# New durations and landing times in the table of a list scheduler, in an eight-core decoder-layer kernel

## The chip, the cores and the metric

The kernel runs on the 8 cores of one Trainium2 chip. All cores run the same program, on different data; each works alone and nothing is exchanged. The time of a run is the device time of the slowest core, in microseconds (us). Cores 0 to 3 are one die, cores 4 to 7 the other. Engines are called PE (TensorE), ACT (ScalarE), DVE (VectorE), POOL (GpSimd) and SP (SyncE); SP and POOL only issue transfers here.

## What is computed

One layer of a hybrid decoder for 4 prompts of 4096 tokens and 128 single sample tokens (model width 1024, FFN width 2816):

```python
def trunk_layer(x, p, c0, n0, m0, buf_k, buf_v):
    x = x + FFN_RES_WEIGHT * swiglu(rms_norm(x, p['ffn1_norm']), p['ffn1_w_gate'], p['ffn1_w_up'], p['ffn1_w_down'])
    h = rms_norm(x, p['mix_norm'])
    proj = h @ p['w_in']
    ...
    y_m, (c1, n1, m1) = mlstm_mixer(q_m, k_m, v_m, o_m, i_m, f_m, p['mlstm_b_i'], p['mlstm_b_f'],
                                    p['mlstm_out_norm'], c0, n0, m0)
    ...
        y_a = swa_banded(q_a, k_a, v_a, p['swa_sinks'])
    ...
    x = x + jnp.concatenate([y_m, y_a], axis=-1) @ p['w_out']
    x = x + FFN_RES_WEIGHT * swiglu(rms_norm(x, p['ffn2_norm']), p['ffn2_w_gate'], p['ffn2_w_up'], p['ffn2_w_down'])
    return x, (new_k, new_v, c1, n1, m1)
```

`swiglu` is `(silu(x @ gate) * (x @ up)) @ down`. The mixer has an mLSTM part (a recurrence over chunks of 128 tokens, 4 heads) and attention with a window of 128 tokens (8 heads). Matrix products are in bf16 with f32 sums.

## The kernel before

**Work of a core.** Two cores share a prompt. Each runs 32 chunks of 128 tokens through the first FFN and the mixer's recurrence: chunks 0 to 15 (the first half of the prompt) in a short form that only carries the mLSTM state, chunks 16 to 31 in full; the second FFN is done for the 16 full chunks. The FFNs run in six passes p = 0 to 5 of 8 chunks (passes 0 and 5 take the 16 sample tokens as a ninth, short chunk): 0 to 3 are the first FFN, 4 and 5 the second. The mixer of the chunks of pass p runs interleaved with the FFN of pass p+1 and later.

**A pass.** Each chunk i is normalised (`fs` on ACT: a pass over 1024 columns and two tiny ones, L1193 to L1197; `fn` on DVE, L1498) and turned by PE (`ft`, 8 transposes, L845), and ACT copies it out of PSUM (L1202). Then come the 22 column blocks j in four groups of 4, 6, 6 and 6, for each token tile the gate product `g` (8 matmuls, L857), on ACT three activations (L1213, L1215, L1217; in pass 0 one, L1211), on DVE a product, the up product `u` (L865), and a DVE product. After each group PE does the down product `dn` for each chunk and each half of the columns (4 or 6 matmuls, L877) and DVE adds it to the rows (L1522). At the end of a pass each finished chunk is stored (`xst`, L687), and the next pass's chunk is loaded into a slot that such a store has freed (`xl`, L632; 10 slots). The mixer loads the stored chunk again (`ml`, L700, two buffers), normalises it (`hn`, ACT L1243 to L1247, DVE L1552) and turns it (`hT`, PE L890); its other stages hang on that. In the attention part, for each of four head pairs, `sc` (scores, L1022 to L1026), `P` (two exponentials on ACT, L1393), `PT` (transposes, L1034) and `pv` (L1043) follow one another.

**The sample tokens** have stages of their own (`s_...`), of the lowest rank, which run beside pass 1: states are loaded, updated and stored (`s_cin`, `s_C` on DVE L1874 and L1880, `s_cout`), then the cached keys are loaded (`s_kl`, after the last state store has landed, since they share memory) and turned on PE (`s_KT`, L1124), and attention ends in `s_OT` (L1155, L1156) and a copy (`s_yTs`, L1468). Only then can the eight blocks of the output weights be loaded (`stage` 8 to 15, L649, three buffers) and copied to bf16 on ACT (`fold` 8 to 15, L1230 and L1232).

**What sets the order.** Nothing is decided on the chip. `plan()` declares every stage with `put(engine, name, us, *first, rank, reader, lands)`: its engine, its estimated duration, the stages it needs, and for a transfer how long it takes to land. `Plan.run` then plays this through in time. An engine that is free takes, among the stages that are ready (all it needs has ended, plus `LATENCY` of the other engine), on PE the one of lowest rank, on the others the one that was ready first. PE's mixer stages have ranks 1.00 to 1.31, by chunk, the FFN's matmuls rank 9, the sample's rank 5. A PE stage also needs one of the 8 PSUM banks, at most 4 for the FFN and 4 for the rest; the bank is given back when its reader has ended. The result is one fixed list for each engine, and a bank for each PE stage. The program executes these lists in order: an instruction whose semaphores are not there holds up all that stands behind it on its engine, on SP the transfers too. The waits themselves come from the dependencies and not from the estimates, so the estimates can move a stage but not break it.

```python
                for ready, key in able[e]:
                    if ready > self.now or (e == 'PE' and not room[key[1][0] in self.FFN]):
                        continue
                    order = self.stages[key][2] if e == 'PE' else (self.stages[key][2][0] == 5, ready)
                    if best is None or order < best[0]:
                        best = (order, ready, key)
```

## Time and profile before

| | |
|---|---|
| time, median of 3 runs | 2192.5 us |
| lowest and highest run | 2144.9 and 2413.6 us |
| the profiled execution | 2143.4 us |
| its span, slowest core (2) | 2141.5 us |
| spans of the cores | 2120.6 to 2141.5 us |
| busy, of the span | PE 92%, DVE 57%, ACT 48%, POOL 7% |
| mean granted PE clock, core 2 | 0.981 |

The profiled execution lies beside the lowest of the three runs. The spread of the three is not the kernel's: in some executions the cores of a die are granted a lower clock, and they take longer. Busy times of PE are modelled, and some matmul records are missing, so a group of 72 matmuls may be shown as 70. In a line of the timeline, the number in brackets is the idle time of the engine before it, and what ended that time. A granted clock of 1.00 is PE's 2.4 GHz level, 0.50 its 1.2 GHz level; a window between them holds some of each.

### The profile page before, as it was taken

How to read it: one execution, taken by the hardware profiler on the slowest of the kernel's cores; microseconds unless marked ns; L12 is line 12 of the kernel's file. 1: busy time of each engine (PE TensorE's matmuls, PEld its weight loads, DVE VectorE, ACT ScalarE, POOL GpSimd, SP SyncE). 2: the span in 40 equal slices, each digit the busy share in tenths (PEclk: the TensorE clock that was granted, in tenths of full speed). 3: DMA queues.
4: the chain of work that ended last, by engine and by line, in shares of the span. 5: the costliest groups of instructions: out<-in, count | busy, mean ns of one | idle time of the engine just before them, and what ended most of it. 6: DMA issues, size and time to landing. Idle time of an engine off the chain costs nothing.

```text
span 2141.5 us, 43896 instructions; the slowest of 8 cores (2120.6 to 2141.5 us)
## 1 busy us (share of the span) xinstructions
PE 1979.3 (92%) x12260; PEld 1061.7 (50%) x12441; DVE 1212.8 (57%) x2863; ACT 1020.9 (48%) x2068; POOL 141.9 (7%) x271
## 2 busy tenths in 40 slices
...
DMA packets 85760, 212.73 MB, mean 99 GB/s; under 512 B 9076, under 2 KB 30872, under 8 KB 84472
## 3 DMA queue, kind: packets, MB, share of 16 engines
...
q14 instruction: 120, 0.98, 0.2%
...
## 4 chain that ended last, share of the span: by engine, by line
PE 69%; DVE 12%; DMA 6%; ACT 6%; issue 5%; DVEq 1%; ACTq 0%; SPq 0%; POOL 0%; POOLq 0%
PE ps L877 18%; PE ps L857 17%; PE ps L865 16%; PE ps L825 7%; PE ps L1060 3%; DMA x<-sb_xr 1%; DVE sb_sg L1478 1%; DVE sb_mix L1478 1%; PE ps L831 1%; DVE sb_actb L1478 1%; DMA sb_xm<-x 1%; PE ps L931 1%; DVE sb_xr L1522 1%; DVE sb_scal L1478 1%; DMA sb_xr<-xa 1%
## 5 line engine op out<-in xcount | busy, mean ns | idle before, releaser
L857 PE MATMUL ps<-sb_hT,sb_wgu 128*128 128x512 bf16 (+2 forms) x2427 | 509.9, 352 | 22.7 <-ACT sb_hT L1202 8.1
L865 PE MATMUL ps<-sb_hT,sb_wgu 128*128 128x512 bf16 (+2 forms) x2412 | 508.1, 352 | 7.8 <-DVE sb_actb L1478 2.2
L877 PE MATMUL ps<-sb_wd,sb_actb 128*128 128x512 bf16 (+1 forms) x2141 | 494.6, 384 | 8.3 <-ACT sb_sg L1211 2.1
L857 PEld LDWEIGHTS ps<-sb_hT,sb_wgu 128*128 128x128 bf16 x2464 | 236.0, 98 | 233.4 <-issue 32.3
L865 PEld LDWEIGHTS ps<-sb_hT,sb_wgu 128*128 128x128 bf16 x2464 | 238.1, 99 | 214.1 <-issue 11.6
L1213 ACT ACTIVATE sb_sg<-ps 128x512 f32<-128x512 f32 (+2 forms) x242 | 135.4, 559 | 436.7 <-PE ps L857 313.3
L877 PEld LDWEIGHTS ps<-sb_wd,sb_actb 128*128 128x128 bf16 (+1 forms) x2200 | 211.7, 99 | 259.5 <-issue 27.7
L1522 DVE SCALAR_TENSOR_TENSOR sb_xr<-ps,sb_xr 128x512 f32<-128x512 f32 x384 | 260.1, 688 | 134.7 <-PE ps L877 133.8
L1478 DVE TENSOR_TENSOR sb_sg<-sb_sg,ps 128x512 f32<-128x512 f32 (+2 forms) x242 | 154.6, 639 | 242.7 <-ACT sb_sg L1217 239.2
L1478 DVE TENSOR_TENSOR sb_actb<-sb_sg,ps 128x512 bf16<-128x512 f32 (+2 forms) x308 | 188.5, 613 | 176.0 <-PE ps L865 138.8
L825 PE MATMUL ps<-sb_win,sb_mix 128*128 128x512 bf16 (+1 forms) x874 | 192.8, 364 | 4.0 <-issue 0.9
L1217 ACT ACTIVATE sb_sg<-sb_sg 128x512 f32<-128x512 f32 (+2 forms) x242 | 143.6, 593 | 23.3 <-ACT sb_sg L1215 1.5
L1215 ACT ACTIVATE sb_sg<-sb_sg 128x512 f32<-128x512 f32 (+2 forms) x242 | 143.6, 594 | 22.5 <-ACT sb_sg L1213 0.4
L797 POOL DMA_DIRECT2D sb_wgu<-wgu x132 | 70.3, 532 | 1159.6 <-PE ps L865 880.5
L825 PEld LDWEIGHTS ps<-sb_win,sb_mix 128*128 128x128 bf16 x904 | 83.2, 98 | 84.1 <-issue 3.7
L806 POOL DMA_DIRECT2D sb_wd<-wd x132 | 70.0, 531 | 792.5 <-PE ps L877 475.5
L1211 ACT ACTIVATE sb_sg<-ps 128x352 f32<-128x352 f32 (+1 forms) x66 | 30.0, 459 | 155.1 <-PE ps L857 155.1
L1498 DVE SCALAR_TENSOR_TENSOR sb_hn<-sb_xr,sb_statF,sb_gain 128x1024 bf16<-128x1024 f32 x48 | 61.5, 1280 | 45.2 <-ACT sb_statF L1197 41.1
L1243 ACT ACTIVATE sb_mix<-sb_xm 128x1024 bf16<-128x1024 f32 x32 | 33.8, 1058 | 76.4 <-DMA sb_xm<-x 55.9
L845 PE MATMUL ps<-sb_identb,sb_hn 128*128 128x128 bf16 (+1 forms) x400 | 32.3, 230 | 38.4 <-DVE sb_hn L1498 28.9
L1393 ACT ACTIVATE sb_mix<-ps,sb_scal 128x256 bf16<-128x256 f32 x128 | 64.3, 551 | 0.1
L1193 ACT ACTIVATE sb_hn<-sb_xr 128x1024 bf16<-128x1024 f32 x48 | 50.8, 1058 | 25.2 <-DMA sb_xr<-x 17.6
...
## 6 DMA issues: line engine op xcount, KB each, us to landing
sb_wgu<-wgu POOLq DMA_DIRECT2D x132, 512.0 KB, 5.7
...
x<-sb_xr SPq DMA_DIRECT2D x32, 512.0 KB, 6.7
sb_xm<-x SPq DMA_DIRECT2D x32, 512.0 KB, 5.4
...
sb_xr<-xa SPq DMA_DIRECT2D x16, 512.0 KB, 15.4
sb_xr<-xb SPq DMA_DIRECT2D x16, 512.0 KB, 5.7
x<-sb_xm SPq DMA_DIRECT2D x16, 512.0 KB, 2.9
```

The lines of the kernel that those rows point to most:

```text
L797: e.dma_start(out=wgu[:, n % RING].rearrange("p g c n -> p (g c n)"), in_=(wgu1_d if p < 4 else wgu2_d)[j]).then_inc(d_wgu[n % RING].sem, 16)
L806: e.dma_start(out=wdv[:, jl, :], in_=(wd1_d if p < 4 else wd2_d)[j * 128:(j + 1) * 128, :]).then_inc(d_wd[jl].sem, 16)
L825: m = e.matmul(psb[bk][:, 0:n], hTr[:, dc, :], winv[:, dc, c0:c0 + n], start=dc == 0, stop=dc == 7)
L857: m = e.matmul(ps[:, 0:w], wgu[:, n % RING, 0, dc, :], hTv[:, dc, t0:t0 + w], start=dc == 0, stop=dc == 7)
L865: m = e.matmul(ps[:, 0:w], wgu[:, n % RING, 1, dc, :], hTv[:, dc, t0:t0 + w], start=dc == 0, stop=dc == 7)
L877: m = e.matmul(ps[0:nt, :], actv[:, jl, i * 128:i * 128 + nt], wdv[:, jl, half * 512:(half + 1) * 512], start=jl == 0, stop=jl == nj - 1)
L1213: e.activation(sg[:, s2, 0:w], ps[:, 0:w], AF.Exp, scale=-1.0).then_inc(*act.up())
L1215: e.activation(sg[:, s2, 0:w], sg[:, s2, 0:w], AF.Ln, bias=1.0).then_inc(*act.up())
L1217: e.activation(sg[:, s2, 0:w], sg[:, s2, 0:w], AF.Exp, scale=-1.0).then_inc(*act.up('sg', p, j, t_))
L1393: a = e.activation(Pb[:, g_, :], pb[:, g_ * 256:(g_ + 1) * 256], AF.Exp, bias=negm[:, hd:hd + 1], scale=rq[:, hd:hd + 1])
L1478: return e.tensor_tensor(*a)
L1522: e.scalar_tensor_tensor(xh, ps[0:rows(i), :], 0.5, xh, ALU.mult, ALU.add).then_inc(*dve.up('acc', p, gi, i, half))
```

## The change

Only numbers in the scheduler's table change: durations of stages, the landing times of two kinds of transfers, and the latency from ACT and DVE to another engine (0.10 to 0.18). Stages, dependencies, ranks and banks' rules stay. What stands in the table of other transfers (the sample's, the output weights' 5.0) and of `s_OT` (2.5) stays too. The core of the diff:

```diff
-    LATENCY = dict(PE=0.25, ACT=0.1, DVE=0.1, SP=0.0, POOL=0.0)
+    LATENCY = dict(PE=0.25, ACT=0.18, DVE=0.18, SP=0.0, POOL=0.0)
...
-            put('DVE', ('fn', p, i), 1.35, ('ACT', ('fs', p, i)), p == 4 and ('SP', ('gain2',)))
+            put('DVE', ('fn', p, i), 1.28, ('ACT', ('fs', p, i)), p == 4 and ('SP', ('gain2',)))
...
-            put('ACT', ('ft', p, i), 1.05, ('PE', ('ft', p, i)))
+            put('ACT', ('ft', p, i), 1.02, ('PE', ('ft', p, i)))
...
-                    put('SP', ('xst', p, i), 0.1, ('DVE', ('dn', p, 3, i, 0)), ('DVE', ('dn', p, 3, i, 1)), lands=4.0)
+                    put('SP', ('xst', p, i), 0.1, ('DVE', ('dn', p, 3, i, 0)), ('DVE', ('dn', p, 3, i, 1)), lands=6.8)
...
-        m('SP', 'ml', 0.1, ('SP', ('xst', p, i)), c >= 2 and (dve('hn', c - 2) if c < 18 else ('SP', ('mst', c - 2))), lands=4.5)
-        m('ACT', 'hn', 1.9, ('SP', ('ml', c)), has(pe('hT', c - 1)), c == 0 and dve('mixbeg'))
+        m('SP', 'ml', 0.1, ('SP', ('xst', p, i)), c >= 2 and (dve('hn', c - 2) if c < 18 else ('SP', ('mst', c - 2))), lands=5.5)
+        m('ACT', 'hn', 1.83, ('SP', ('ml', c)), has(pe('hT', c - 1)), c == 0 and dve('mixbeg'))
...
-            s('ACT', 'P', 1.4, dve('sc', c, hp))
+            s('ACT', 'P', 1.12, dve('sc', c, hp))
```

Most other durations move by less than 0.15; larger are, on ACT, `D` (1.6 to 1.14) and `ka` (1.6 to 1.21), and on DVE `upd` (1.6 to 1.12) and `ybm` (1.5 to 1.14). In `dn` each DVE addition goes from 0.8 to 0.69. The lists of PE, DVE, ACT and SP change; POOL's (the weight loads) does not. The same stages stand in them. Up to the end of pass 0, PE's list is the same but for the banks.

**Place 1, PE at the end of pass 0.** The list behind the last `g` and `u` (L865) of pass 0. L877 is `dn`, 6 matmuls for each half of a chunk; L845 is `ft` of pass 1, L890 `hT`, L898 the mixer's gate product, L825 its k and v. Before:

```order
L877 MATMUL ps<-sb_wd,sb_actb 128x512 x72
L890 MATMUL ps<-sb_identb,sb_mix 128x128 x8
L877 MATMUL ps<-sb_wd,sb_actb 128x512 x12
L845 MATMUL ps<-sb_identb,sb_hn 128x128 x8
L898 MATMUL ps<-sb_mix,sb_win 4x128 x16
L845 MATMUL ps<-sb_identb,sb_hn 128x128 x8
L825 MATMUL ps<-sb_win,sb_mix 128x512 x16
```

Of the change:

```order
L877 MATMUL ps<-sb_wd,sb_actb 128x512 x90
L845 MATMUL ps<-sb_identb,sb_hn 128x128 x8
L877 MATMUL ps<-sb_wd,sb_actb 128x512 x6
L890 MATMUL ps<-sb_identb,sb_mix 128x128 x8
L877 MATMUL ps<-sb_wd,sb_actb 16x512 x6
L845 MATMUL ps<-sb_identb,sb_hn 128x128 x8
L877 MATMUL ps<-sb_wd,sb_actb 16x512 x6
L845 MATMUL ps<-sb_identb,sb_hn 128x128 x8
L898 MATMUL ps<-sb_mix,sb_win 4x128 x16
```

The first `hT` stood behind 12 half chunks of `dn` and now stands behind 16 and an `ft`, and that `ft` is now the first stage that needs something new, behind 15. The ends of passes 1, 2 and 3 are alike (before: `hT` behind 13, 12 and 12 halves; now the `ft` behind 15 and `hT` behind 16 and that `ft` in all three). At the end of pass 4, which has no mixer behind it, the first `ft` moves from behind 13 halves to behind 15. On SP, the third store of a pass moves ahead of the first `xl` and `ml` at each of these five places, and at the end of pass 1 the last of the output weights' loads moves ahead of the first store.

**Place 2, PE at the sample's cached keys, in pass 1.** L1124 is `s_KT` (4 transposes each), L1108 the sum of squares and L1113 and L1118 small products of the sample's, L857 and L865 are `g` and `u`. Before:

```order
L857 MATMUL ps<-sb_hT,sb_wgu 128x512 x8
L1108 MATMUL ps<-sb_mix,sb_onesf 128x64
L865 MATMUL ps<-sb_hT,sb_wgu 128x512 x8
L857 MATMUL ps<-sb_hT,sb_wgu 128x512 x8
L865 MATMUL ps<-sb_hT,sb_wgu 128x512 x8
L857 MATMUL ps<-sb_hT,sb_wgu 128x512 x8
L1113 MATMUL ps<-sb_identb,sb_wout 128x16 x4
L1124 MATMUL ps<-sb_identf,sb_wout 128x128 x8
```

Of the change (L1104 is the last product of the state update):

```order
L1104 MATMUL ps<-sb_wout,sb_onesb 128x512
L857 MATMUL ps<-sb_hT,sb_wgu 128x512 x8
L865 MATMUL ps<-sb_hT,sb_wgu 128x512 x8
L857 MATMUL ps<-sb_hT,sb_wgu 128x512 x8
L865 MATMUL ps<-sb_hT,sb_wgu 128x512 x8
L877 MATMUL ps<-sb_wd,sb_actb 128x512 x18
L1108 MATMUL ps<-sb_mix,sb_onesf 128x64
L877 MATMUL ps<-sb_wd,sb_actb 128x512 x30
L1124 MATMUL ps<-sb_identf,sb_wout 128x128 x8
```

The whole chain stands earlier: `s_KT` was in the fourth group's `g` and `u`, and is now in the third group's `dn`, where DVE reaches the last state update before that group's first `dn`.

**Place 3, ACT at the output weights, end of pass 1.** L1230 and L1232 are the eight `fold`s, L1213 to L1217 the three activations of one `g`. Before, the folds stand behind the last but one `g` and then together:

```order
L1213 ACTIVATE sb_sg<-ps 128x512
L1215 ACTIVATE sb_sg<-sb_sg 128x512
L1217 ACTIVATE sb_sg<-sb_sg 128x512
L1230 ACTIVATE sb_wout<-sb_mix,sb_gonc 128x1024 x2
L1213 ACTIVATE sb_sg<-ps 128x512
L1215 ACTIVATE sb_sg<-sb_sg 128x512
L1217 ACTIVATE sb_sg<-sb_sg 128x512
L1230 ACTIVATE sb_wout<-sb_mix,sb_gonc 128x1024 x2
L1232 ACTIVATE sb_wout<-sb_mix 128x1024 x4
```

Of the change:

```order
L1230 ACTIVATE sb_wout<-sb_mix,sb_gonc 128x1024 x2
L1213 ACTIVATE sb_sg<-ps 128x512
L1215 ACTIVATE sb_sg<-sb_sg 128x512
L1217 ACTIVATE sb_sg<-sb_sg 128x512
L1230 ACTIVATE sb_wout<-sb_mix,sb_gonc 128x1024
L1213 ACTIVATE sb_sg<-ps 128x512
L1215 ACTIVATE sb_sg<-sb_sg 128x512
L1217 ACTIVATE sb_sg<-sb_sg 128x512
L1230 ACTIVATE sb_wout<-sb_mix,sb_gonc 128x1024
```

and so on: with the sample's chain earlier, six `g`s (blocks 18 to 21) now stand between folds.

## Rows read from the trace of the kernel before

**Rows 1.** The page, part 1: busy time, share, instructions of each engine.

```profile
PE 1979.3 (92%) x12260; PEld 1061.7 (50%) x12441; DVE 1212.8 (57%) x2863; ACT 1020.9 (48%) x2068; POOL 141.9 (7%) x271
```

**Rows 2.** Waits of PE: what waited for what: us in total, times, longest.

```profile
PE ps L890 <- DVE sb_mix L1552: 27.2, 7, 7.1
PE ps L1034 <- ACT sb_mix L1393: 11.6, 8, 3.7
```

**Rows 3.** Timeline of PE at four passes' ends: start, us, instructions, [idle before].

```profile
280.54 15.49 PE L877 MATMUL ps<-sb_wd,sb_actb 128*128 128x512 bf16 x70
...
301.69 1.01 PE L890 MATMUL ps<-sb_identb,sb_mix 128*128 128x128 bf16 x8 [5.66 <-DVE sb_mix L1552]
...
654.96 1.01 PE L890 MATMUL ps<-sb_identb,sb_mix 128*128 128x128 bf16 x8 [7.07 <-DVE sb_mix L1552]
...
952.70 1.01 PE L890 MATMUL ps<-sb_identb,sb_mix 128*128 128x128 bf16 x8 [5.47 <-DVE sb_mix L1552]
...
1416.07 1.01 PE L890 MATMUL ps<-sb_identb,sb_mix 128*128 128x128 bf16 x8 [3.89 <-DVE sb_mix L1552]
```

**Rows 4.** Timeline of SP and ACT at the end of pass 0.

```profile
290.79 0.37 SPq L700 DMA_DIRECT2D sb_xm<-x  x1
...
297.47 1.06 ACT L1243 ACTIVATE sb_mix<-sb_xm 128x1024 bf16<-128x1024 f32 x1 [17.52 <-DMA sb_xm<-x]
...
298.69 1.28 ACT L1245 ACT_TABLE_LOAD   x1
```

**Rows 5.** The page, part 6: issues, KB each, median us to landing.

```profile
x<-sb_xr SPq DMA_DIRECT2D x32, 512.0 KB, 6.7
sb_xm<-x SPq DMA_DIRECT2D x32, 512.0 KB, 5.4
...
sC<-sb_wout SPq DMA_DIRECT2D x8, 512.0 KB, 5.6
sb_mix<-wout SPq DMA_DIRECT2D x8, 512.0 KB, 7.2
```

**Rows 6.** Windows: length, busy PE, PEld, DVE, ACT, POOL, then clock, DMA share, GB/s.

```profile
296.00:310.00 14.00, 8.29 (x59) 4.80 (x60) 6.38 (x8) 11.19 (x22) 0.00 (x0) 0.76 1.00 370
...
645.00:662.00 17.00, 9.71 (x53) 5.01 (x53) 6.29 (x8) 10.74 (x21) 0.00 (x0) 0.70 0.88 294
...
584.00:592.00 8.00, 7.50 (x29) 4.10 (x30) 0.85 (x2) 1.78 (x3) 0.53 (x1) 0.68 0.28 72
```

**Rows 7.** A window of 2 us inside the first of rows 6.

```profile
298.00:300.00 2.00, 0.00 (x0) 0.00 (x0) 0.00 (x0) 1.91 (x4) 0.00 (x0) 0.74 0.98 320
```

**Rows 8.** Windows of the full mixer chunks (two), and of pass 4's end.

```profile
972.00:1296.00 324.00, 298.74 (x2177) 167.88 (x2213) 210.91 (x618) 200.08 (x458) 14.35 (x28) 0.99 0.29 66
1458.00:1782.00 324.00, 299.64 (x2167) 166.33 (x2205) 215.11 (x641) 198.71 (x450) 13.78 (x26) 0.99 0.27 59
1877.00:1905.00 28.00, 18.96 (x142) 11.20 (x141) 15.72 (x19) 21.29 (x45) 2.13 (x4) 0.97 0.73 208
```

**Rows 9.** Timeline at the cached keys: last state update, key load, transposes.

```profile
564.66 1.13 DVE L1880 SCALAR_TENSOR_TENSOR sb_wout<-ps,sb_mix,sb_wout 128x128 f32<-128x128 f32 x4 [0.18 <-DVE sb_wout L1874]
...
580.29 6.60 SPq L760 DMA_DIRECT2D sb_wout<-cK  x2
...
584.50 1.94 PE L1124 MATMUL ps<-sb_identf,sb_wout 128*128 128x128 f32 x8 [8.43 <-DMA sb_wout<-cK]
```

**Rows 10.** Timeline at `s_OT`: its first matmul, weight loads, first two folds.

```profile
612.44 0.16 PE L1155 MATMUL ps<-sb_mix,sb_wout 128*128 128x4 bf16 x1
...
620.38 16.54 SPq L649 DMA_DIRECT2D sb_mix<-wout  x7
...
628.16 2.39 ACT L1230 ACTIVATE sb_wout<-sb_mix,sb_gonc 128x1024 bf16<-128x1024 f32 x2
```

**Rows 11.** The page, part 5: one of `g`'s three activations; `P`'s exponentials.

```profile
L1213 ACT ACTIVATE sb_sg<-ps 128x512 f32<-128x512 f32 (+2 forms) x242 | 135.4, 559 | 436.7 <-PE ps L857 313.3
...
L1393 ACT ACTIVATE sb_mix<-ps,sb_scal 128x256 bf16<-128x256 f32 x128 | 64.3, 551 | 0.1
```

More of the change, by code:

```diff
@@ L255, in mixer @@
-        m('DVE', 'gate', 2.6, act('gate', c), c == 16 and ('SP', ('bi',)))
-        m('PE', 'k', 1.75, act('hT', c), has(pe('upd', c - 1)), was(pe('sm', c - 1)), was(pe('kT', c - 1)), reader='ACT')
-        m('ACT', 'k', 0.65, pe('k', c))
-        m('PE', 'v', 1.75, act('hT', c), was(pe('num', c - 1)), has(dve('vw', c - 1)), reader='DVE')
-        m('DVE', 'v', 0.7, pe('v', c))
-        m('PE', 'scal', 1.2, dve('gate', c), reader='DVE')
+        m('ACT', 'gate', 0.76, pe('gate', c), has(dve('gate', c - 1)), c == 16 and dve('rebase'))
@@ L261, in mixer @@
+        m('DVE', 'gate', 2.4, act('gate', c), c == 16 and ('SP', ('bi',)))
+        m('PE', 'k', 1.87, act('hT', c), has(pe('upd', c - 1)), was(pe('sm', c - 1)), was(pe('kT', c - 1)), reader='ACT')
+        m('ACT', 'k', 0.6, pe('k', c))
+        m('PE', 'v', 1.87, act('hT', c), was(pe('num', c - 1)), has(dve('vw', c - 1)), reader='DVE')
+        m('DVE', 'v', 0.69, pe('v', c))
+        m('PE', 'scal', 1.23, dve('gate', c), reader='DVE')
         m('DVE', 'scal', 1.0, pe('scal', c), c > 17 and dve('sm', c - 2), c > 1 and dve('upd', c - 2), c > 17 and dve('qC', c - 2), c == 16 and dve('rebase'))
-        m('ACT', 'scal2', 0.3, dve('scal', c))
+        m('ACT', 'scal2', 0.21, dve('scal', c))
@@ L271, in mixer @@
+            m('ACT', 'kaT', 0.27, pe('kaT', c))
         if full:
-            m('PE', 'q', 2.0, act('hT', c), *[was(pe(n, c - 1)) for n in ('S', 'qC', 'sm')], reader='ACT')
-            m('ACT', 'q', 0.65, pe('q', c), c == 16 and act('fold', 15))
-            m('PE', 'kT', 0.35, act('k', c), was(pe('S', c - 1)), reader='ACT')
+            m('PE', 'q', 1.95, act('hT', c), *[was(pe(n, c - 1)) for n in ('S', 'qC', 'sm')], reader='ACT')
+            m('ACT', 'q', 0.6, pe('q', c), c == 16 and act('fold', 15))
@@ L275, in mixer @@
+            m('PE', 'kT', 0.39, act('k', c), was(pe('S', c - 1)), reader='ACT')
             m('ACT', 'kT', 0.6, pe('kT', c), c == 16 and act('fold', 15))
-            m('PE', 'D', 1.4, dve('gate', c), dve('scal', c), was(dve('S', c - 1)), was(dve('rms1', c - 1)), reader='ACT')
-            m('ACT', 'D', 1.6, pe('D', c), c == 16 and act('fold', 15))
-            m('PE', 'qa', 1.75, act('hT', c), was(pe('qaT', c - 1)), was(act('qa2', c - 1)), reader='DVE')
-            m('ACT', 'qa', 1.25, pe('qa', c), c == 16 and act('fold', 15))
@@ L280, in mixer @@
-            m('DVE', 'qa', 0.75, act('qa', c))
-            m('ACT', 'qa2', 0.65, dve('qa', c), *[was(dve('sc', c - 1, hp)) for hp in range(4)], *[was(act('P', c - 1, hp)) for hp in range(4)])
-            m('PE', 'qaT', 0.35, act('qa', c), *[was(pe('sc', c - 1, hp)) for hp in range(4)], reader='ACT')
-            m('ACT', 'qaT', 0.6, pe('qaT', c))
-            m('PE', 'S', 0.35, act('kT', c), act('q', c), act('D', c), was(pe('num', c - 1)), was(pe('sm', c - 1)), reader='DVE')
+            m('PE', 'D', 1.46, dve('gate', c), dve('scal', c), was(dve('S', c - 1)), was(dve('rms1', c - 1)), reader='ACT')
@@ new lines, in mixer @@
+            m('ACT', 'D', 1.14, pe('D', c), c == 16 and act('fold', 15))
+            m('PE', 'qa', 1.87, act('hT', c), was(pe('qaT', c - 1)), was(act('qa2', c - 1)), reader='DVE')
+            m('ACT', 'qa', 1.27, pe('qa', c), c == 16 and act('fold', 15))
+            m('DVE', 'qa', 0.69, act('qa', c))
+            m('ACT', 'qa2', 0.6, dve('qa', c), *[was(dve('sc', c - 1, hp)) for hp in range(4)], *[was(act('P', c - 1, hp)) for hp in range(4)])
+            m('PE', 'qaT', 0.39, act('qa', c), *[was(pe('sc', c - 1, hp)) for hp in range(4)], reader='ACT')
```

68 lines of the change are left out of this document (34 added, 34 removed).

## The prediction, made before the changed kernel ran

> **What bounds the kernel now.** I read first the busy times on the page [rows 1]: PE works 1979.3 of 2141.5 us, so 162.2 us is all that an order can win, apart from what the clock costs. No stage is added, removed or resized, so PE's work is the same afterwards, and the term to work out is its idle time. The start and all of pass 0 but its end run in the same PE order, and POOL's list does not change, so I leave those alone. Then the waits of PE [rows 2]: the longest are of two kinds, `hT` (L890) for its normalised rows, 27.2 us in 7 waits, and `PT` (L1034) for `P`, 11.6 us in 8. The timeline shows where the first kind is [rows 3]: 5.66, 7.07, 5.47 and 3.89 us, 22.1 together, each at the end of a pass. The windows [rows 8] show the rest: in the two stretches with full mixer chunks PE idles 25.3 and 24.4 us, mostly in pieces under a microsecond. At the end of pass 4 it idles 9.0 of 28 us.
>
> Why the four waits exist shows on SP and ACT [rows 4]: the mixer's load is issued at 290.79, after the store has landed, and ACT starts on it at 297.47, while PE had run out of the 12 half chunks put ahead of `hT`. The table had 4.0 us for the store and 4.5 for the load; the page has 6.7 and 5.4 [rows 5]. The clock adds to it: in the 14 us around the first wait the granted clock is 0.76 [rows 6], so 6.7 us were at 1.2 GHz, and since the fall lies at about 299 [rows 7] and PE resumes at 301.69, some 60% of that was work at half speed. The second place has 10.2 us of it (17 us at 0.70); for the other two I take the first's 6.7. Together 30.3 us, 60% of it at half speed: 9.1 us. So the four places cost 22.1 + 9.1 = 31.2 us.
>
> **The change, part by part.** *Ends of passes 0 to 3.* A `dn` half costs PE 1.29 us (15.49 / 12) [rows 3]. At the end of pass 0 `ft`, now the first in need of a load, stands behind 15 halves: PE is there at 280.5 + 15 x 1.29 = 299.9. Its rows come no sooner than the mixer's did, at 297.5; ACT then needs 3.1 (1.83 of the new table and the activation table's load of 1.28 [rows 4]), DVE 1.28 of the new table, the handovers 0.3: 302.2. So PE idles 2.3 there. `hT` follows a half later and finds its rows. But behind it the halves are used up, and ACT owes, for each chunk pair, two normalisations of 1.83 and two copies of 1.02 (the new table's values): the mixer's gate product must wait for ACT's copy, at about 1 us in pass 0 (two short halves are left as cover) and 3 us in passes 1 to 3. I get 3.1, 5.2, 5.2 and 3.6 us for the four places (the last has its load 1.6 us earlier in its pass), 17.1 in pieces under 3 us, which I take not to cost clock. Gain 31.2 - 17.1 = **14 us**. Bounds: all 31 if ACT keeps up; nothing if it is the same wait at another stage.
>
> *End of pass 4.* SP no longer holds the third store behind a load that waits for the first store's landing, so the later loads of the pass come 1 to 4 us sooner; of 9.0 us idle I take **4** (bounds 0 and 9).
>
> *Cached keys.* PE waits 8.43 us for the load, and of the 8 us from 584 on the clock is 0.68 [rows 6, 9], 5.1 us at 1.2 GHz, nearly all after PE resumes: 2.3 us. The store of the last state was ready at 565.8, the keys' load was issued only at 580.3. In the new order DVE does that update some 6 us after its last product, not 14, and the store takes 5.6 [rows 5] if the six down-weight loads of the next group are not beside it as they were, the keys 4.2 more: about 16.5 us. PE has four `g` and `u` of 8 matmuls at 0.22 (15.49 / 70 [rows 3]), eight halves and a small product in between: 17.6. Gain 8.4 + 2.3 less 1 for the thin margin: **10 us** (bounds 3, if the store lands as late as before, and 11).
>
> *Folds.* Here the change costs. From `s_OT`'s first matmul at 612.44 to the weight loads at 620.38 are 7.9 us [rows 10], some 7 of them `s_OT`'s against 2.5 in the table, and the first fold ran 7.8 us after the loads' issue, median 7.2 [rows 5] against 5.0 in the table. Before, the folds stood where ACT had nothing else. Now `g`s stand behind them: a `g` takes 2.0 us of ACT (three passes of 0.6, [rows 11]), a fold 1.2 (2.39 for two, [rows 10]), of the 3.5 us that PE needs for a tile's `g` and `u`. Going through the list with loads of 7 us, ACT falls 3 to 5 us behind PE, and the banks let PE run on for about 2.5: **4.5 us** lost (bounds 0, with loads of 5, and 8, with loads of 8 to 9).
>
> *Full mixer chunks.* The `PT` waits (11.6) and the 5.1 us of `hT` waits that are not at a pass's end [rows 2] have the same root, a mixer load that the table has too short, and it gets 1.0 us more. With the clock after two of them, some 2 us, 18.7; half of it is **9 us**. The 33 us in small pieces I leave alone: they come from which stage is behind which on ACT and DVE, and the new lists are as much shuffled as corrected. Bounds: 30 gained, 20 lost.
>
> Sum, against the profiled execution: 2143.4 - 14 - 4 - 10 + 4.5 - 9 = 2110.9, say **2110 us** (-1.6%). The lowest of the three runs, 2144.9, agrees with the profiled one; the median of 2192.5 is a disturbed run and I don't reckon from it.
>
> **Two rules of the Trainium skill.** Row first: around the first wait the 16 DMA engines are full, share 1.00 at 370 GB/s [rows 6], and the change puts a third store of 512 KB ahead of the two loads that PE waits for. By the row that is 1.4 us later at each of five places if the store wholly precedes them. The Trainium skill, "DMA: Bandwidth & Descriptors", section "Issuing engines are not separate DMA queues", says that transfers of all engines run on the same 16 DMA engines and interleave; by it POOL's loads would be in the same race, and the delay would be less than the whole 1.4 each.
> Second: I price idle pieces under 3 us without a clock loss, as the stretches of rows 8 have 0.99 with 25 us idle. The Trainium skill, "TensorE: Matmul & The Clock Gate", section "A second HAM failure mode: psum-queue depth-cycling", says that frequent micro-idles between groups of matmuls can make the clock swing between its two levels; by that rule the 17 us left at the passes' ends could keep their 9 us of clock loss, and the sum would be 2119.
>
> **Rivals.**
> *Most stalls go* (the short pieces were errors of the table too): passes' ends -23, pass 4's -6, keys -10, folds 0, mixer -20: 2143.4 - 59 = 2084. For it: the new numbers lie beside the page's. Against: `s_OT` and the output weights' loads, where they are furthest off, are left as they were, and at the passes' ends ACT has the work that it had.
> *New waits eat it*: the third store takes 5 x 1.4 = 7 of the gain, the folds cost 8, the mixer gives nothing: 2143.4 - 14 + 7 - 4 - 10 + 8 = 2130. The same time would come if the clock kept its loss and the mixer gained nothing. That the change does nothing at all, 2143, goes with this case; against it, the lists differ just where the long waits are.
> *Slower*: the old durations were too long on ACT and DVE (`P` 1.40 against two exponentials of 0.55 [rows 11]) and this was slack: a stage was put behind others that PE could do meanwhile. With 16 chunks, 4 head pairs and 3 handovers each, 192 waits are cut finer. If PE now waits 0.17 us more at each (33 / 192), the gain is gone; at 0.28, what `P` was shortened by, it loses 54 and the time is 2143.4 - 33 + 54 = 2164. Against: the latency goes up by 0.08, and PE takes the other group's matmuls when the list has any.
>
> **Numbers.** 2110 and its own surroundings (2098 to 2125): 0.47. Most stalls go: 0.20. New waits or nothing: 0.25. Slower: 0.08. The range reaches to the middle of the two neighbours: 2082 to 2145, with about 0.2 outside. About 2% is what a measurement of this kernel can tell from no change; faster by over 2% is below 2100.5: the case of 2084 and the lower edge of the first, and a bit more for the unknown mixer term, 0.30. Slower by over 2% is above 2186, 0.04. The rest, 0.66, within.
>
> **What would show it.** On the page PE's busy time stays at 1979 within 10 us and the span falls by some 33. No `hT` wait of over 3 us at a pass's end, but an `ft` (L845) wait of 1 to 3 us and a gate product (L898) wait of 1 to 3; the 14 us windows there at a clock above 0.9. `s_KT` without a wait of over 2 us. ACT waits for output weights between `g`s of blocks 18 to 20, and PE waits of 1 to 2 us beside them, 4 to 5 together. The windows of full mixer chunks with some 40 us idle in place of 50. Wrong is the forecast if single waits of over 3 us stand at new places in the mixer, if the small pieces shrink or grow by over 15 us, or if the pass ends keep their low clock.

## The result and the profile after

The changed kernel is slower: 2193.9 us (median of 4 runs, 2187.3 to 2215.8), and against the kernel before the ratio is 1.022, with a 95% interval of [1.016, 1.028]. The ratios here and below leave out executions that a lower clock of one die had slowed, so of the kernel before two are left, 2144.9 and 2156.1 us. The profiled execution took 2187.3 us, its spans are 2165.5 to 2185.5 us: +44 where -33 was forecast, outside the range of 2082 to 2145.

The page after, parts 1 and 6 (against [rows 1, 5]):

```profile
PE 2012.9 (92%) x12441; PEld 1063.5 (49%) x12441; DVE 1216.1 (56%) x2863; ACT 1021.7 (47%) x2068; POOL 141.6 (6%) x271
...
x<-sb_xr SPq DMA_DIRECT2D x32, 512.0 KB, 8.5
sb_xm<-x SPq DMA_DIRECT2D x32, 512.0 KB, 4.5
...
sb_xr<-xb SPq DMA_DIRECT2D x16, 512.0 KB, 10.6
```

PE's 1979.3 in [rows 1] lacks 181 matmul records, so the two busy times must not be compared (the cores of the kernel before with all records have 1987 to 1998 us). I look at cores with all records. The windows below are cut where DVE starts the first addition (L1522) of the last group of passes 0, 2 and 4; so the first is "passes 1 and 2" (short mixer chunks and the sample beside them, with the ends of passes 0 and 1), the second "passes 3 and 4" (full chunks, with the ends of passes 2 and 3). They hold the same 3485 and 5927 matmuls in both kernels. Before, core 5 (length, PE busy, clock, DMA share, GB/s):

```profile
281.52:935.03 653.51, 618.76 (x3485) 0.97 0.52 116
935.03:1862.93 927.90, 873.71 (x5927) 0.99 0.35 78
```

After, core 3:

```profile
281.66:966.19 684.53, 631.71 (x3485) 0.97 0.50 110
966.19:1905.59 939.40, 876.54 (x5927) 0.99 0.35 78
```

Passes 1 and 2 cost 31.0 us more: 18.1 of it idle time (34.8 to 52.8), 12.9 the same matmuls taking longer. Passes 3 and 4 cost 11.5: 8.7 idle, 2.8 the same matmuls taking longer. The rest of the program is the same within 4 us. The waits of PE after, on the page's core, which is core 3 (what waited for what: us, times, longest; against [rows 2]):

```profile
PE ps L845 <- DVE sb_hn L1498: 42.2, 14, 18.9
PE ps L857 <- ACT sb_hT L1202: 12.0, 6, 4.3
PE ps L898 <- ACT sb_mix L1254: 9.9, 5, 4.0
PE ps L877 <- DVE sb_xr L1522: 7.2, 7, 2.0
...
PE ps L994 <- ACT sb_sg L1215: 4.2, 4, 1.1
```

The wait of 18.9 us belongs to the kernel's start; before it was 18.1. The long `PT` and `hT` waits (L1034, L890) have left the top of the list; what stands there, apart from the start, are waits of 1 to 4 us, most of them at stages that waited less before or not at all.

**The ends of the passes.** PE's timeline after, at the four places of [rows 3]:

```profile
302.32 0.61 PE L845 MATMUL ps<-sb_identb,sb_hn 128*128 128x128 bf16 x8 [2.64 <-ACT sb_scal L1247]
...
310.83 0.61 PE L845 MATMUL ps<-sb_identb,sb_hn 128*128 128x128 bf16 x8 [1.13 <-DVE sb_hn L1498]
...
679.19 1.01 PE L845 MATMUL ps<-sb_identb,sb_hn 128*128 128x128 bf16 x8 [3.23 <-DVE sb_hn L1498]
682.47 1.86 PE L898 MATMUL ps<-sb_mix,sb_win 128*4 128x128 bf16 x16 [2.27 <-ACT sb_mix L1254]
...
989.48 0.61 PE L845 MATMUL ps<-sb_identb,sb_hn 128*128 128x128 bf16 x8 [1.97 <-DVE sb_hn L1498]
994.06 1.86 PE L898 MATMUL ps<-sb_mix,sb_win 128*4 128x128 bf16 x16 [3.98 <-ACT sb_mix L1254]
...
1456.49 1.01 PE L845 MATMUL ps<-sb_identb,sb_hn 128*128 128x128 bf16 x8 [2.55 <-DVE sb_hn L1498]
1460.49 1.87 PE L898 MATMUL ps<-sb_mix,sb_win 128*4 128x128 bf16 x16 [2.99 <-ACT sb_mix L1254]
```

And the windows around them, one at the cached keys, and the end of pass 4 (last):

```profile
297.00:311.00 14.00, 10.23 (x59) 0.88 1.03 333
676.00:690.00 14.00, 8.54 (x47) 0.63 1.02 287
577.00:591.00 14.00, 13.37 (x68) 1.00 0.31 89
990.00:1004.00 14.00, 10.03 (x65) 0.76 0.98 266
1453.00:1467.00 14.00, 8.46 (x62) 0.76 1.06 341
...
1924.00:1952.00 28.00, 19.09 (x132) 0.82 0.48 146
```

The waits are those foretold (`ft` at 302.32; 302.2 was worked out), except that the second one of pass 0 is another `ft`'s and not the gate product's. But they add up to 20.8 us, and the clock did not come back: 0.88, 0.63, 0.76 and 0.76 mean 3.4 + 10.4 + 6.7 + 6.7 = 27.2 us at 1.2 GHz (14 x 2 x (1 - clock)). Priced as for [rows 6] (60% of it work at half speed, an estimate) that is 8.2 us. So the four places cost 29.0 us where they cost 31.2. Counted from the trace's clock records and matmuls, PE worked 19.4 us at 1.2 GHz at the four places and 20.1 before, so the loss is 9.7 us for 10.1: the gain is again 2 us.

**Pass 1.** DVE's waits for transfers between 281 and 660 us; before there is none (`sC` are the sample's states, L1478 with `sb_wout` is a product of their update):

```profile
DVE sb_wout L1478 <- DMA sb_wout<-sC: 8.5, 2, 5.6
```

DVE and then PE there:

```profile
450.37 0.69 DVE L1478 TENSOR_TENSOR sb_wout<-sb_wout,ps 128x512 f32<-128x512 f32 x1 [5.59 <-DMA sb_wout<-sC]
451.16 0.69 DVE L1867 TENSOR_REDUCE sb_mix<-sb_wout 128x4 f32<-128x512 f32 x1
451.76 0.68 DVE L1478 TENSOR_TENSOR sb_sg<-sb_sg,ps 128x512 f32<-128x512 f32 x1
```

```profile
451.20 1.89 PE L865 MATMUL ps<-sb_hT,sb_wgu 128*128 128x512 bf16 x8 [2.29 <-DVE sb_wout L1478]
...
533.28 1.89 PE L857 MATMUL ps<-sb_hT,sb_wgu 128*128 128x512 bf16 x8 [2.66 <-DVE sb_wout L1478]
```

The sample's state update stands ahead of the FFN's product on DVE and its load is not there yet, so the FFN stands too; of the 8.5 us some 5 reach PE (2.29 and 2.66). The table has 6.0 us for that load, and the change left it. The longest waits of PE between 281 and 660 us, the first `ft` (2.6) left out:

```profile
PE ps L929 <- DVE sb_sc L1602: 3.7, 1, 3.7
PE ps L1099 <- DVE sb_wout L1880: 3.6, 3, 1.5
PE ps L857 <- DVE sb_wout L1478: 2.7, 1, 2.7
...
PE ps L865 <- DVE sb_wout L1478: 2.5, 2, 2.3
PE ps L1104 <- DVE sb_wout L1880: 2.1, 2, 1.1
```

L1099 and L1104 are the sample's products, which wait for the state update (L1880): 5.7 us, before 1.2.

### The profile page after: what moved, and what is told of

Same layout as the page of the kernel before. It is cut to its first block, busy times and chain, and to the rows that moved or that the text cites. A ratio compares the mean times of both kernels' runs of the same rounds, so it can differ in the third digit from the quotient of the medians.

```text
span 2185.5 us, 44077 instructions; the slowest of 8 cores (2165.5 to 2185.5 us)
## 1 busy us (share of the span) xinstructions
PE 2012.9 (92%) x12441; PEld 1063.5 (49%) x12441; DVE 1216.1 (56%) x2863; ACT 1021.7 (47%) x2068; POOL 141.6 (6%) x271
## 4 chain that ended last, share of the span: by engine, by line
PE 67%; DVE 12%; ACT 7%; DMA 6%; issue 6%; DVEq 1%; SPq 0%; ACTq 0%; POOL 0%; POOLq 0%
PE ps L857 18%; PE ps L877 16%; PE ps L865 16%; PE ps L825 6%; PE ps L1060 3%; DVE sb_xr L1522 2%; DMA sb_xr<-xa 1%; DMA sb_xr<-xb 1%; ACT sb_hn L1193 1%; DMA x<-sb_xr 1%; DVE sb_scal L1478 1%; PE ps L898 1%; PE ps L931 1%; DVE sb_scal L1728 1%; DMA sb_wout<-sC 1%
## 5 line engine op out<-in xcount | busy, mean ns | idle before, releaser
L857 PE MATMUL ps<-sb_hT,sb_wgu 128*128 128x512 bf16 (+2 forms) x2464 | 519.9, 355 | 26.8 <-ACT sb_hT L1202 12.0
L865 PE MATMUL ps<-sb_hT,sb_wgu 128*128 128x512 bf16 (+2 forms) x2464 | 519.8, 355 | 7.2 <-DVE sb_sg L1478 3.1
L877 PE MATMUL ps<-sb_wd,sb_actb 128*128 128x512 bf16 (+1 forms) x2200 | 494.4, 381 | 11.8 <-DVE sb_xr L1522 7.2
L857 PEld LDWEIGHTS ps<-sb_hT,sb_wgu 128*128 128x128 bf16 x2464 | 237.1, 99 | 247.2 <-issue 44.9
L1213 ACT ACTIVATE sb_sg<-ps 128x512 f32<-128x512 f32 (+2 forms) x242 | 135.2, 559 | 458.5 <-PE ps L857 371.6
L865 PEld LDWEIGHTS ps<-sb_hT,sb_wgu 128*128 128x128 bf16 x2464 | 238.3, 99 | 223.6 <-issue 20.7
L877 PEld LDWEIGHTS ps<-sb_wd,sb_actb 128*128 128x128 bf16 (+1 forms) x2200 | 209.3, 97 | 267.8 <-issue 29.2
L1522 DVE SCALAR_TENSOR_TENSOR sb_xr<-ps,sb_xr 128x512 f32<-128x512 f32 x384 | 261.1, 689 | 126.3 <-PE ps L877 123.7
L1478 DVE TENSOR_TENSOR sb_sg<-sb_sg,ps 128x512 f32<-128x512 f32 (+2 forms) x242 | 154.6, 639 | 270.7 <-ACT sb_sg L1217 270.7
L1478 DVE TENSOR_TENSOR sb_actb<-sb_sg,ps 128x512 bf16<-128x512 f32 (+2 forms) x308 | 188.6, 613 | 179.3 <-PE ps L865 134.0
L825 PE MATMUL ps<-sb_win,sb_mix 128*128 128x512 bf16 (+1 forms) x904 | 204.0, 374 | 6.4 <-ACT sb_mix L1272 1.7
L1217 ACT ACTIVATE sb_sg<-sb_sg 128x512 f32<-128x512 f32 (+2 forms) x242 | 143.3, 592 | 23.0 <-ACT sb_sg L1215 1.1
L1215 ACT ACTIVATE sb_sg<-sb_sg 128x512 f32<-128x512 f32 (+2 forms) x242 | 143.3, 592 | 22.7 <-ACT sb_sg L1213 0.7
L825 PEld LDWEIGHTS ps<-sb_win,sb_mix 128*128 128x128 bf16 x904 | 84.7, 100 | 97.2 <-issue 22.7
L1193 ACT ACTIVATE sb_hn<-sb_xr 128x1024 bf16<-128x1024 f32 x48 | 50.7, 1057 | 105.8 <-DMA sb_xr<-xb 36.2
L845 PE MATMUL ps<-sb_identb,sb_hn 128*128 128x128 bf16 (+1 forms) x400 | 34.5, 240 | 51.4 <-DVE sb_hn L1498 42.2
L845 PEld LDWEIGHTS ps<-sb_identb,sb_hn 128*128 128x128 bf16 (+1 forms) x400 | 28.0, 108 | 61.8 <-issue 58.6
## 6 DMA issues: line engine op xcount, KB each, us to landing
sb_xr<-xb SPq DMA_DIRECT2D x16, 512.0 KB, 10.6
```

The costliest lines, as they stand in the source:

```text
L825: m = e.matmul(psb[bk][:, 0:n], hTr[:, dc, :], winv[:, dc, c0:c0 + n], start=dc == 0, stop=dc == 7)
L857: m = e.matmul(ps[:, 0:w], wgu[:, n % RING, 0, dc, :], hTv[:, dc, t0:t0 + w], start=dc == 0, stop=dc == 7)
L865: m = e.matmul(ps[:, 0:w], wgu[:, n % RING, 1, dc, :], hTv[:, dc, t0:t0 + w], start=dc == 0, stop=dc == 7)
L877: m = e.matmul(ps[0:nt, :], actv[:, jl, i * 128:i * 128 + nt], wdv[:, jl, half * 512:(half + 1) * 512], start=jl == 0, stop=jl == nj - 1)
L1193: e.activation(hn[0:nt, i % 2, :], xrow(p, i), AF.Square, accum_out=ss).then_inc(*act.up())
L1213: e.activation(sg[:, s2, 0:w], ps[:, 0:w], AF.Exp, scale=-1.0).then_inc(*act.up())
```

## The experiments

Each kernel was timed beside the kernel before. "Passes 1 and 2" and "passes 3 and 4" are the windows above, in us, as the median of the eight cores of the profiled execution (before: 652.5, cores 649 to 656, and 926.0, cores 919 to 929; changed: 681.4, cores 677 to 687, and 938.8, cores 934 to 941).

| kernel | ratio to before, interval | passes 1, 2 | passes 3, 4 |
|---|---|---|---|
| changed | 1.022 [1.016, 1.028] | 681.4 | 938.8 |
| e1_landings | 1.006 [0.999, 1.013] | 666.8 | 915.7 |
| e2_no_landings | 1.017 [1.007, 1.026] | 662.9 | 939.0 |
| e3_actdve | 1.010 [1.006, 1.014] | 660.4 | 930.9 |
| e4_pe | 1.003 [0.999, 1.006] | 669.5 | 907.4 |
| e5_sample_times | 1.020 [1.019, 1.022] | 679.5 | 939.3 |
| e6_old_actdve | 1.003 [1.002, 1.005] | 665.7 | 919.7 |
| e7_old_mixer_actdve | 1.004 [1.002, 1.006] | 673.1 | 913.6 |
| e8_latency | 0.993 [0.991, 0.996] | 668.9 | 895.1 |
| e9_full_008 | 0.993 [0.991, 0.994] | 652.8 | 905.3 |
| e10_full_025 | 0.990 [0.988, 0.992] | 654.7 | 898.1 |
| e11_full_minus | 0.997 [0.996, 0.999] | 652.2 | 918.4 |
| e12_after_full_025 | 1.021 [1.019, 1.022] | 683.3 | 935.1 |
| e13_full_new | 1.005 [1.003, 1.007] | 652.0 | 935.0 |
| e14_full_P | 1.000 [0.998, 1.001] | 652.2 | 923.4 |
| e15_full_four | 1.001 [1.000, 1.003] | 652.8 | 925.2 |
| e18_full_plus001 | 0.997 [0.995, 0.998] | 652.2 | 916.1 |
| e16_full_longer | **0.983 [0.981, 0.985]** | 652.4 | **884.6** |
| e17_short_new | 1.003 [1.002, 1.005] | 663.4 | 921.5 |

**The parts of the change.** Landing times alone:

```diff
-  put('SP', ('xst', p, i), ..., lands=4.0)
+  put('SP', ('xst', p, i), ..., lands=6.8)
-  m('SP', 'ml', 0.1, ..., lands=4.5)
+  m('SP', 'ml', 0.1, ..., lands=5.5)
```

> The kernel before with only the two landing times of the change (the store of a pass's result 4.0 to 6.8, the mixer's load 4.5 to 5.5); 58 other numbers stay old. Theory L (the landing times hold the loss: stages are put later than they need be, and SP's list moves): slower than before by 25 to 45 us. Theory D (the durations of ACT and DVE hold it, the landings are the good part of the change): faster by 10 to 25 us, since the waits of 5.66, 7.07, 5.47 and 3.89 us at the ends of the passes go. Theory R (each new set of numbers deals a new list, and the list before was a good deal): slower by 5 to 30, with new waits in pass 1 at other places than in the changed kernel.

All but them, the changed kernel with

```diff
-  ('xst', p, i), ..., lands=6.8)
+  ('xst', p, i), ..., lands=4.0)
-  'ml', ..., lands=5.5)
+  'ml', ..., lands=4.5)
```

> The changed kernel with the two landing times put back to 4.0 and 4.5; all other numbers new. Theory L: within 10 us of the kernel before. Theory D: as slow as the changed kernel or slower, +40 to +60 against before, with the long waits at the ends of the passes back. Theory R: somewhere between +10 and +45, not the difference of the changed kernel less that of e1_landings.

The durations of ACT and DVE and the latency alone:

```diff
-    LATENCY = dict(PE=0.25, ACT=0.1, DVE=0.1, SP=0.0, POOL=0.0)
+    LATENCY = dict(PE=0.25, ACT=0.18, DVE=0.18, SP=0.0, POOL=0.0)
-            s('ACT', 'P', 1.4, dve('sc', c, hp))
+            s('ACT', 'P', 1.12, dve('sc', c, hp))
...
```

> The kernel before with the new durations of ScalarE and VectorE stages and the new handover latency of 0.18 alone (33 lines); TensorE's durations and the landing times stay old. Theory D (the old ones were too long and that was slack): slower than before by 30 to 50 us, most of it in pieces under 2 us. Theory L: within 10 us of before. Theory R: slower by 5 to 30.

TensorE's durations alone:

```diff
-    gu_us = lambda p, t: 8 * (tiles(p)[t][1] / 2400 + 0.004)
+    gu_us = lambda p, t: 8 * (tiles(p)[t][1] / 2400 + 0.003)
-        m('PE', 'k', 1.75, ...)
+        m('PE', 'k', 1.87, ...)
...
```

> The kernel before with TensorE's new durations alone (25 lines, among them 0.05 us more for each half of a down product and 0.008 us less for each gate or up product). Theories L and D: within 5 us of before, since none of their causes is in it. Theory R: slower by 5 to 30 us all the same, because the order is dealt anew.

L (the landing times hold the loss) is out: the landings alone cost 0.6%, 13 us, and not clearly that (the interval reaches below 1), where 25 to 45 were expected. D (the durations of ACT and DVE hold it) had the landings alone as a gain of 10 to 25 us, and e3_actdve at 30 to 50 us slower, where 1.0% is 22. The ranges of R (every new set of numbers deals a new list, and the one before was a good deal) hold the totals of e1 and e3; e4_pe is not clear of no change, and e2_no_landings has just the changed kernel's loss less that of e1 (1.7% for 2.2 - 0.6), which R had excluded. The windows say more. Passes 3 and 4 follow D: slow in the two kernels that have the new ACT and DVE numbers, quicker than before in the two that have not. Passes 1 and 2 follow R: all four are 8 to 17 us slower than before, whatever was edited.

**The sample's own numbers**, in the changed kernel:

```diff
-            SP(6.0, ('s_cin', bt), ...)
+            SP(10.0, ('s_cin', bt), ...)
-            SP(4.0, ('s_cout', bt), ...)
+            SP(5.6, ('s_cout', bt), ...)
-            SP(5.0, ('s_kl', h), ...)
+            SP(7.0, ('s_kl', h), ...)
-            SP(5.0, ('s_vl', h), ...)
+            SP(7.0, ('s_vl', h), ...)
-        PE(2.5, ('s_OT',), ...)
+        PE(7.0, ('s_OT',), ...)
-            SP(5.0, ('stage', k), ...)
+            SP(7.2, ('stage', k), ...)
```

> The changed kernel with the sample's own numbers, which the change had left, set to what the trace has or more: the load of a state 6.0 to 10.0, its store 4.0 to 5.6, the loads of cached keys and values 5.0 to 7.0, the output weights' load 5.0 to 7.2, the product s_OT 2.5 to 7.0. Theory Q (the uncorrected state loads make VectorE, whose queue is in order, stand for a load while its work for the FFN waits behind; 8.5 us of such waits in pass 1, none in the kernel before): pass 1 from its start to its last group gets 10 to 16 us shorter, the whole 10 to 20 us. Theory R (each set of numbers is a new deal): pass 1 changes by up to 12 us either way, and the other passes too.

Pass 1 alone became 6.3 us shorter (370.8 to 364.5), pass 2 became 6.6 longer (309.8 to 316.4): nothing is gained, as R allows and Q (the state loads hold pass 1 up, with 10 to 20 us to win) does not. DVE still waits there, now once:

```profile
DVE sb_wout L1478 <- DMA sb_wout<-sC: 6.4, 1, 6.4
```

Q names a real wait, but putting its number right in the table did not take it away.

**Which of the ACT and DVE numbers.** All of them put back in the changed kernel (22 ACT and 10 DVE lines, and the latency), and then only the mixer's, such as

```diff
-            s('ACT', 'P', 1.12, dve('sc', c, hp))
+            s('ACT', 'P', 1.4, dve('sc', c, hp))
-            m('ACT', 'D', 1.14, pe('D', c), c == 16 and act('fold', 15))
+            m('ACT', 'D', 1.6, pe('D', c), c == 16 and act('fold', 15))
...
```

> The changed kernel with all durations of ScalarE and VectorE and the latency put back: that leaves TensorE's new durations and the new landing times (27 lines). The two parts alone gave -11 and -8 us of passes 3 and 4 in profiled runs. Theory D (ScalarE's and VectorE's shorter numbers take the slack out of the mixer's handovers): passes 3 and 4 at 455 and 460 us as in either part, 20 us under the changed kernel there, and the whole 30 to 40 us under it, at or below the kernel before. Theory R: whatever the parts gave does not carry over; passes 3 and 4 anywhere from 455 to 475.

> The changed kernel with only the mixer's durations of ScalarE and VectorE put back; those of the FFN (normalisation, gate, product, sum) and the latency stay new. If the mixer's numbers hold the loss of passes 3 and 4 (theory D in its form of the prediction: P, D, ka, ybm, upd cut by 0.28 to 0.48 us each): those passes like e6_old_actdve, within 5 us. If the FFN's numbers hold it: like the changed kernel, 468 and 471 us.

Putting back the mixer's alone takes passes 3 and 4 from 938.8 to 913.6, 6 us below e6_old_actdve, and the ratio from 1.022 to 1.004: most of the measurable loss. In passes 3 and 4 the FFN's new numbers do no harm.

**The latency alone**, an edit meant as a control:

```diff
-    LATENCY = dict(PE=0.25, ACT=0.1, DVE=0.1, SP=0.0, POOL=0.0)
+    LATENCY = dict(PE=0.25, ACT=0.18, DVE=0.18, SP=0.0, POOL=0.0)
```

> The kernel before with only the handover latency of ScalarE and VectorE raised from 0.10 to 0.18: one line, no duration. It is a small, well-meant edit, so it measures how much a new deal alone moves. Theories D, L, Q: within 5 us of before in all passes. Theory R: passes differ by 5 to 15 us each, of either sign, and the total by 5 to 25.

Passes 1 and 2 lost 16 us, passes 3 and 4 gained 31, and the kernel is faster than before; D, L and Q had no pass moving by over 5. That gave a new theory, S: the planner needs slack, that is more time than the chip takes, in the handovers of the full chunks.

**Slack as a delay**, in full chunks alone, so that all lists up to chunk 16 are those of before:

```diff
+    FULL = 0.08
...
-    (self.LATENCY[f[0]] if f[0] != k[0] else 0.0)
+    (self.LATENCY[f[0]] + (self.FULL if f[0] in ('ACT', 'DVE') and 1.16 <= self.stages[k][2][0] < 2 else 0.0) if f[0] != k[0] else 0.0)
```

> The kernel before with 0.08 us more for each handover from ScalarE or VectorE to a stage of a full mixer chunk (chunks 16 to 31), and nothing else: the lists of all engines are those of before up to the first stages of chunk 16, so passes 0 to 2 must take what they took. e8_latency, with 0.08 everywhere, gave -16 and -11 us in passes 3 and 4 and lost 18 in passes 1 and 2. Theory S (slack on the mixer's handovers is worth time): -16 and -11 again, the whole 20 to 27 us under before, ratio about 0.988. Theory R (that gain was the luck of one deal): passes 3 and 4 each within -5 to +15 of before.

With `FULL = 0.25`:

> As e9_full_008 with 0.25 us more for each handover into a full mixer chunk. Theory S: at least as good as 0.08 or a little better in passes 3 and 4 (the handovers that PE meets late are fewer), until the delay that the planner believes in makes it leave PE's list with gaps of its own; 20 to 35 us under before. Theory R: no relation to the dose; the two passes anywhere from -15 to +15.

With `FULL = -0.08`:

> As e9_full_008 with 0.08 us less (0.02 in place of 0.10) for each handover into a full mixer chunk, the other sign. Theory S: passes 3 and 4 slower, by 5 to 15 us each, passes 0 to 2 as before. Theory R: as likely faster as slower.

With `FULL = 0.25` in the changed kernel:

> The changed kernel, all its shorter durations kept, with 0.25 us more for each handover from ScalarE or VectorE into a full mixer chunk. If what the shorter durations of the mixer took away was slack, and slack of any kind does, passes 3 and 4 come back from 468 and 471 us to 445 to 458 each, and the whole is 20 to 40 us under the changed kernel. If the old durations were right in themselves for some stage (which one would have to be found), the latency doesn't mend it: passes 3 and 4 stay above 463.

More delay is better by 21 and 28 us in passes 3 and 4 (less than S expected for 0.08, more than R did), but less delay is better too, by 8, against the expectation of S, and in the changed kernel 0.25 us mends only 4 of the 20 to 40 us. A delay does not replace what the shorter durations took.

**The new numbers by themselves in full chunks**: all 25 (theory M: these exact numbers cost time by themselves), `P` alone, and the four other large cuts:

```diff
-            s('ACT', 'P', 1.4, dve('sc', c, hp))
+            s('ACT', 'P', 1.12 if full else 1.4, dve('sc', c, hp))
...
```

> The kernel before with the change's durations of ScalarE and VectorE for the full mixer chunks alone (16 to 31; 25 numbers); all lists are those of before up to chunk 16. So far passes 3 and 4 together took 931 to 939 us in all five kernels that have these new numbers and 895 to 926 in all nine that have the old ones (before: 926, changed: 939). Theory M (these exact durations cost time in full chunks in themselves): 931 to 940 for passes 3 and 4, passes 1 and 2 at 652 like before, the whole 5 to 14 us over before. Theory R (it needs the other numbers too, or it was chance): anywhere from 895 to 926.

> The kernel before with one number of the change, P 1.40 to 1.12, in full chunks: the softmax exponentials, four per chunk, the largest total that the change took out (4 x 0.28 a chunk). If P carries the loss of theory M (it is the handover that PE waited for most, 11.6 us before): 931 or more in passes 3 and 4. Otherwise 900 to 926.

> The kernel before with the four other large cuts of the change in full chunks: ka 1.60 to 1.21, D 1.60 to 1.14 on ScalarE, upd 1.60 to 1.12 and ybm 1.50 to 1.14 on VectorE. If these carry the loss of theory M: 931 or more in passes 3 and 4. Otherwise 900 to 926.

And the control for chance, 0.01 us more on each of 40 durations:

```diff
-            s('ACT', 'P', 1.4, dve('sc', c, hp))
+            s('ACT', 'P', 1.41 if full else 1.4, dve('sc', c, hp))
...
```

> A control for chance: the kernel before with every duration of ScalarE and VectorE in full chunks longer by 0.01 us, an edit without a meaning. Passes 3 and 4 stood at 926 before. What they move here is what a mere new deal of these two passes does: theory R expects 5 to 20 us of either sign; if it is under 3 us the differences seen so far have causes of their own.

The full set gives 935.0, as theory M has it; neither part does it alone. The control moved the same passes by 10 us, so one comparison of two lists proves nothing below that, and 935.0 against 926.0 is below it. What counts is the whole table: the six kernels with all the new ACT and DVE numbers in full chunks stand at 930.9 to 939.3 (mean 936), the fourteen others at 884.6 to 926.0 (mean 912). The two sets of medians do not touch, though only 5 us lie between them, single cores overlap, and e5 and e12 are edits of the changed kernel and no deals of their own. The kernel before is the slowest of the fourteen: in passes 3 and 4 it had a poor list of its kind, and so the change cost only 12.8 us there.

**More slack in the durations**, the opposite of the change: 15% on each of the 40 in full chunks:

```diff
-            s('ACT', 'P', 1.4, dve('sc', c, hp))
+            s('ACT', 'P', 1.61 if full else 1.4, dve('sc', c, hp))
-            m('ACT', 'D', 1.6, pe('D', c), ...)
+            m('ACT', 'D', 1.84 if full else 1.6, pe('D', c), ...)
...
```

> The kernel before with every duration of ScalarE and VectorE in full chunks longer by 15%. Theory S (the planner needs slack in these numbers; the exact ones have none): passes 3 and 4 together at 895 to 912 us (before 926, the control with 0.01 us 916, the change's exact numbers 935), the whole 14 to 30 us under before. If only the exact set is a bad one and more slack does nothing: 912 to 930.

The best kernel of all, 2109.0 us, 1.7% faster than before, and faster than S had it (895 to 912 for passes 3 and 4). The gain of 41 us there is four times what the control moved. The table of all kernels agrees: the three others that add delay to the old durations (e8, e9, e10) have 895.1 to 905.3, and the ten others of the fourteen 907.4 to 926.0. Passes 3 and 4 of e16_full_longer on core 7 (the same columns):

```profile
936.14:1830.99 894.85, 862.19 (x5927) 0.99 0.36 81
```

and those of e13_full_new, with the exact numbers, on core 5:

```profile
937.37:1874.65 937.28, 875.11 (x5927) 0.99 0.35 77
```

Idle time is 32.7 us against 62.2 (before 54.2), and the same matmuls take 12.9 us less. That goes with the number of breaks, 68 against 145: a group of 8 matmuls that starts 1.73 us after the one before is shown as 1.89 us long, so each break adds some 0.16 us to the busy time, 12 us in all (an estimate). What the list does differently can be counted on PE's list with the old table's PE durations, median over chunks 17 to 31: between `D` and `S` PE has 3.8 us of other work with the longer numbers and 2.7 with the exact ones, between `S` and `num` 4.1 and 2.8, between `sc` and `PT` 6.6 and 5.0. The list of the kernel before has 2.7, 2.8 and 5.2, all but the exact ones' figures. So these counts go with the gain of e16, but they do not show what separates the exact numbers from the old ones; that stays open. Over the twenty kernels the third count goes with the time of passes 3 and 4 best (rank correlation -0.67).

**The short chunks' numbers alone** (`1.12 if c < 16 else 1.6` for `upd`, and so on):

> The kernel before with the change's durations of ScalarE and VectorE for the short mixer chunks alone (0 to 15). Before, passes 1 and 2 took 652 us; every one of the nine kernels whose lists differ from before in pass 1 took 660 to 683. Theory M (the exact numbers do it): 675 or more in passes 1 and 2. Theory R (before had a good deal there and any other is worse): 660 to 674, as e8_latency's 669 with no duration changed. If the short chunks' numbers have no part: 652 to 658.

663.4, in the band of theory R (M had 675 or more): a smaller loss than the latency alone gave (668.9), with no duration changed.

## Why the prediction was wrong

*Ends of passes 0 to 3 (-14): the places right, the price wrong.* The stages that wait, and when, came as worked out but for one `ft`, 20.8 us of idle time for 17.1. The step that failed is "in pieces under 3 us, which I take not to cost clock": 8.2 us of clock loss stayed. The gain was 2 us (31.2 - 29.0). The two stretches from which I took that price [rows 8] have 25 us of idle time spread over 324 us, these have 4 to 6 us within 14. The Trainium skill, "TensorE: Matmul & The Clock Gate", section "A second HAM failure mode: psum-queue depth-cycling", says that PE idling for short times between groups of matmuls, often enough, makes the clock swing between its two levels. The four windows agree in so far as the clock fell there with no wait of over 4 us; passes 3 and 4 have 144 breaks where there were 109 and a clock of 0.99 as before, so the number of breaks does not do it by itself. Neither the length of the waits nor their number was tried by itself.

*End of pass 4 (-4): none.* PE works 19.09 of 28 us, against 18.96 [rows 8], at a clock of 0.82 for 0.97. The last `ft` starts 41.1 us after the last group's first addition, where it was 39.4, so the later loads did not help: the transfers are slower on the page, the store 8.5 us for 6.7, the row loads 10.6 for 5.7.

*Cached keys (-10): right.* The transposes at 584.51 wait 0.26 us for 8.43, and the clock is 1.00 for 0.68; a new wait of 1.50 us at L1108 takes some of it back.

*Folds (+4.5): about nothing.* Between 612 and 672 us PE waits 1.0 us in all; ACT did not wait for an output weight there.

*Full mixer chunks (-9): wrong in sign.* Of passes 3 and 4 the whole +11.5 us is theirs, as the two passes' ends in them gained nothing: 20 us missed. The step that failed was "half of it is 9 us", with the 33 us in small pieces left alone. The `PT` and `hT` waits did go, and the pieces grew by more: idle pieces under 1 us from 23.0 to 36.2 us, pieces of 1 to 3 us from 15.1 to 22.7, longer ones from 16.1 to 4.0 (cores 5 and 3). The 33 us were read too high as well: the windows of [rows 8] are of a core with missing matmul records, and on core 5 they have 19.6 and 22.5 us idle in place of 25.3 and 24.4 (after, with all records, the windows 34 and 44 us later have 23.2 and 23.0). The rival *Slower* had this mechanism (old durations too long, which was slack), and I gave it 0.08. The table of all kernels bears out that the new numbers make slow lists and that slack added to the old ones makes quick ones. That the new numbers are slow because they lack slack is argued from that, and no run shows which stages it is: `P` by itself, which I had named as its case, does nothing (e14), nor do the four other large cuts (e15).

*The short chunks and the sample chain: no term at all.* This is the largest miss. The step that failed is that the sum has nothing for them, without a reason given. Passes 1 and 2 gained 10 at the keys and still lost 31, so some 41 us were lost in stages that I had only named. What can be said of them: in the nine kernels that keep the list of before in passes 1 and 2 (before among them) they take 652.0 to 654.7 us; in the eleven others, of which e12 has the changed kernel's list there, 660.4 to 683.3. Every part of the change, and the latency alone, costs 8 to 17. The list before is the best of the eleven, which no row of its profile shows. Seen are the state loads' waits on DVE (8.5 us, some 5 of them on PE; the one try to remove them gained nothing), PE's waits for the state update (5.7 us for 1.2) and one of 3.7 us at L929. PE's idle time in the two passes grew by 18.1 us net of the 8 saved at the keys, and it worked 39.8 us at 1.2 GHz for 22.3, which is 8.7 us lost. Why a new list is worse here in all ten cases stays open.

*The sum*, against the profiled execution of before: ends +12 against the forecast, pass 4's end +4, folds -4, full chunks +20, short chunks and sample +41; 2110 + 73 = 2183, where 2187.3 were measured. The 4 us that are left lie outside the two windows, nearly all behind the second (279.9 us for 276.3), where the end of pass 4 stands.

"PE's work is the same afterwards" missed too: the count is the same, its time is not. On the windows above, 15.7 of the 42.5 us are the same matmuls taking longer. In passes 1 and 2, 8.7 of the 12.9 us come from a lower clock. In passes 3 and 4 the clock gave 1.9 us back (19.1 us of work at 1.2 GHz for 22.9). The rest goes with the breaks, 72 for 40 and 144 for 109.
